# Residual block on eight cores: from the tenth tile on, h and y are transposed by DMA instead of by TensorE

## The chip, the cores and the metric

The kernel runs on the 8 cores of one Trainium2 chip. Each core takes one half of one of the four sequences; no data passes between cores. The metric is the device time in microseconds of the slowest core. Engines are PE (TensorE), DVE (VectorE), ACT (ScalarE), POOL (GpSimd) and SP (SyncE, which only issues DMA here).

## The reference

For every sequence (8192 rows of 1024) one layer is computed:

```python
mod = c @ w_ada[l] + b_ada[l]
shift, scale, gate = jnp.split(mod, 3, axis=-1)
h = rms_norm(x, norm_g[l]) * (1.0 + scale[:, None, :]) + shift[:, None, :]
proj = h @ w_in[l]                       # q|k|v|u of 512 columns each, z of 1024
q = rms_norm(proj[..., :o1].reshape(B, S, N_HEADS, HEAD_DIM), q_norm_g[l])
k = rms_norm(proj[..., o1:o2].reshape(B, S, N_HEADS, HEAD_DIM), k_norm_g[l])
a_out = chunk_attention(q, k, v, rel_bias[l])          # own chunk of 64 and 8 to the left, 8 heads of 64
p_out = multiscale_pool(u, w_pool[l], pool_scale[l])   # trailing means over 2, 4, 8, 16 rows
y = jnp.concatenate([a_out, p_out], axis=-1) * jax.nn.silu(z)
x = x + gate[:, None, :] * (y @ w_out[l])
```

## The kernel before

A core works through 36 tiles of 128 rows: tiles 0 to 3 are the halo (keys and values only), tiles 4 to 35 are its own. The program is written by hand, one instruction list per engine, with semaphores between them. The main loop has the same form on each engine: in step s, tile a = s is projected, tile b = s - 1 goes through attention, tile c = s - 2 is turned and multiplied by W_out (`stages`, `emitted`), and nxt = s + 1 is prepared. Steps run from 4 to 37; the last two have no tile a.

What one step holds on PE, in order: `scores(b, 0)`, the q and k projections, `scores(b, 1)`, `pv(b, 0)`, `turn_y(c)`, the v and u projections, `scores(b, 2)`, `pv(b, 1)`, `outp(c, 0)`, `turn_q`, `scores(b, 3)`, `pv(b, 2)`, `outp(c, 1)`, `turn_k`, `turn_h(nxt)`, `scores(b, 4)`, `pv(b, 3)`, the two z projections, `conv` (the pooling as banded matrices), `pv(b, 4)`. Projections and output are chains of 8 matmuls of 128x512 (L360, L462); scores are L418, PV is L441.

PE multiplies by a stationary operand with the contracted dimension on the partitions, so h and y must be turned: `turn_h` (L342) and `turn_y` (L450) are 8 transposes of 128x128 each, written to a PSUM bank, which ACT then copies to SBUF: `copy_hT` (L581) to hT, `copy_yT` (L642) to yT (a part of the tensor `late`, as is yb, the y before the turn). h is made by DVE (`scale_h` L721, `shift_h` L725, into hb) one step ahead. y is made by DVE: `y_att` (L796, L797, L800) at the start of step s for tile s - 2, `y_pool` (L778) one step earlier.

Four PSUM banks are shared by all of these; a dictionary `held` remembers whose reader must have finished before a bank is taken again, and `take` waits for it. The scores have two banks of their own (Sc) and PV accumulates in two more (O). DVE adds the bias to the scores of groups 2 to 4 (`add_bias`, L785), ACT takes their exponential (`expo`, L636; groups 0 and 1 L633), and `pv` of the group waits for that. SP issues all loads (`load_x` L245, the tile for the norm; `load_xr` L254, the same rows for the residual), POOL the stores (L992) from the buffers xr, of which there are three, so that an xr load waits for a store.

Of the kernel before, what the change touches and what calls it, by code (L numbers as in the profile page):

```python
# [16 lines left out]
NHALO = 4  # L17
# [7 lines left out]
NYT = 4  # L25
# [4 lines left out]

BQ, BK, BYT, BV, BU, BO0, BQT, BKT, BO1, BHT, BZ0, BZ1, BCV = 1, 3, 0, 2, 0, 2, 1, 3, 0, 2, 1, 3, 2

# [24 lines left out]

    "y_turned", "yT_set", "out_mm", "out_set",
)


def build_program():
# [28 lines left out]
    with ExitStack() as st:  # L91
# [116 lines left out]
        def out_bank(j, n):  # L208
            return (BO1, BO0)[n] if j in (5, 7) else (BO0, BO1)[n]


        @block.sync
        def _(sp):
# [104 lines left out]
            load_xr(NHALO)  # L318
            load_xr(NHALO + 1)
            load_xr(NHALO + 2)  # L320
            for j in range(10, NT + 3):
                if 10 < j < NT:
                    load_x(j)
                if NHALO <= j - 3 < NT:
                    load_xr(j - 3)


        @block.tensor
        def _(pe):
# [56 lines left out]
            def conv(j):  # L386
                if j == NHALO:
                    pe.wait_ge(S["band_in"], 16 * 4)
                Acur, Aprv = (Ac0, Ap0) if j == NHALO else (Ac, Ap)
                pe.wait_ge(S["u_set"], nu(j))  # L390
                take(BCV)
                for g in range(4):
                    gs = slice(g * 128, (g + 1) * 128)
                    pe.matmul(bank[BCV][:, gs], lhsT=Acur[:, gs], rhs=ub[j % 3][:, gs], start=True, stop=False)
                    m = pe.matmul(bank[BCV][:, gs], lhsT=Aprv[:, gs], rhs=ub[(j - 1) % 3][:, gs], start=False, stop=True)
                m.then_inc(S["conv_mm"], 1)
                held[BCV] = ("ypool_set", no(j))

# [55 lines left out]
            def outp(j, n):  # L454
                b = out_bank(j, n)
                if n == 0:
# [45 lines left out]
            proj(NHALO - 1, 3, BU, "u_mm", "u_set", 1)  # L502
            turn_k(NHALO - 1)
            for s in range(NHALO, STEPS):
# [4 lines left out]
                if a is not None:  # L509
                    pe.wait_ge(S["hT_set"], a + 1)  # L510
                    proj(a, 0, BQ, "q_mm", "qn_set", no(a))
                    proj(a, 1, BK, "k_mm", "kn_set", a + 1)
                if b is not None:
                    scores(b, 1)
                    pv(b, 0)
                if c is not None:
                    turn_y(c)
                if a is not None:
                    proj(a, 2, BV, "v_mm", "v_set", no(a))
                if b is not None and not outs:  # L520
# [42 lines left out]
        def _(act):  # L563
            def stats(j):
                act.wait_ge(S["x_in%d" % (j % XR)], 16 * (j // XR + 1))
                if j >= 2:
                    act.wait_ge(S["h_turned"], j - 1)
# [15 lines left out]
            def copy_v(j):  # L583
                act.wait_ge(S["v_mm"], j + 1)
                if no(j) > 2:

                    act.wait_ge(S["pv_mm"], unit(j - 2, 4))
                act.activation(out=Vaug[:, j % NSLOT, :, 0:64], in_=bank[BV][:, :].rearrange("p (h d) -> p h d", d=64), func=AF.Copy).then_inc(S["v_set"], 1)

            def copy_u(j):  # L590
                act.wait_ge(S["u_mm"], nu(j))
                if nu(j) > 3:
                    act.wait_ge(S["conv_mm"], nu(j) - 3)
                act.activation(out=ub[j % 3][:], in_=bank[BU][:, :], func=AF.Copy).then_inc(S["u_set"], 1)

# [12 lines left out]
            def tanh_z(j, zi):  # L608
                b = (BZ0, BZ1)[zi]
                act.wait_ge(S["z%d_mm" % zi], no(j))  # L610
# [69 lines left out]
            for s in range(NHALO, STEPS):  # L680
# [3 lines left out]
                if a is not None:  # L684
                    square_q(a)
                    square_k(a)
                if c is not None:
                    copy_yT(c)
# [14 lines left out]
                if a is not None:  # L703
                    copy_kT(a)
                if nxt is not None:
                    copy_hT(nxt)
# [10 lines left out]
        def _(dve):  # L717
# [400 lines left out]
```

## Time and profile before

| | us |
|---|---|
| median of 3 runs | 775.5 (774.69 to 853.92) |
| the profiled execution, slowest core's whole time | 773.91 |
| span of its slowest core (core 1) | 772.3 |
| spans of the 8 cores | 764.8 to 772.3 |

| engine | busy us | share of the span |
|---|---|---|
| PE | 672.3 | 87% |
| DVE | 507.1 | 66% |
| ACT | 445.5 | 58% |
| POOL | 235.7 | 31% |

A timeline row gives the start of a group of instructions, its duration, the engine, the line, what is written from what, and how many instructions it has. PE's matmuls overlap, so what a group costs PE is the distance from its start to the start of the next, not the duration of its record. The first 200 us hold the setup (conditioning, weights) and the halo; from there on the steps repeat.

### The profile page before, as it was taken

To read this page: it belongs to the slowest core of one execution; us is meant where nothing else is said; L and a number is where in the kernel's file an instruction comes from. 1 tells how busy PE (TensorE), PEld (TensorE's weight loads), DVE (VectorE), ACT (ScalarE), POOL (GpSimd) and SP (SyncE) were. 2 spreads that over 40 slices of the span, in tenths; PEclk is the share of its full clock that TensorE was granted. 3 is DMA by queue.
4 is the path that set the end of the run, shared out by engine and by line. 5 is a ranking of instruction groups with operands and counts; after the bars stand their busy time and mean duration, and the time that the engine had idled before them with its cause. 6 is when DMAs were issued, how large, how long until landed. Compare 5 with 4: busy or idle time off the path is not lost.

```text
span 772.3 us, 17452 instructions; the slowest of 8 cores (764.8 to 772.3 us)
## 1 busy us (share of the span) xinstructions
PE 672.3 (87%) x5828; PEld 358.5 (46%) x5828; DVE 507.1 (66%) x652; ACT 445.5 (58%) x746; POOL 235.7 (31%) x248
## 2 busy tenths in 40 slices
PE   0147776977999999999999999999999999999963
PEld 0013533434555555555555555555555555555531
DVE  4557267677676777677777776776777777777541
ACT  0135445555565666666666666666666666666541
POOL 1104132345333333333333333333333333332200
PEclk9758989998999999999999999999999999999977
DMA  7999468023233222222222222222222222111101
GB/s 239 278 333 314 173 210 280 21 90 138 68 124 137 84 84 83 84 82 84 83 84 83 83 83 83 83 84 83 84 83 84 83 83 84 55 57 56 57 27 55
DMA packets 26108, 86.11 MB, mean 112 GB/s; under 512 B 3491, under 2 KB 4003, under 8 KB 25894
## 3 DMA queue, kind: packets, MB, share of 16 engines
q1 hardware_dynamic: 21414, 68.22, 27.1%
q0 software_dynamic: 4608, 16.78, 5.3%
q8 instruction: 50, 0.82, 0.4%
q14 instruction: 36, 0.29, 0.1%
HBM read 68.21 MB, written 16.78 MB: 110 GB/s over the span
## 4 chain that ended last, share of the span: by engine, by line
PE 76%; DMA 7%; DVE 5%; issue 3%; ACT 3%; SPq 2%; POOL 2%; DVEq 0%; ACTq 0%; POOLq 0%
PE bank L360 42%; PE bank L462 14%; PE O L441 7%; PE Sc L418 6%; DMA sb_shared<-w_ada 2%; DMA sb_xt<-xo 2%; PE bank L450 2%; DMA sb_xt<-xh 2%; PE bank L342 2%; SPq L225 1%; DVE sb_shared L785 1%; POOL sb_rq L976 1%; ACT sb_shared L636 1%; DVE sb_hb L725 1%; DMA sb_xr<-w_ada 1%
## 5 line engine op out<-in xcount | busy, mean ns | idle before, releaser
L360 PE MATMUL bank<-sb_Wb,sb_hT 128*128 128x512 bf16 x1608 | 378.1, 388 | 12.8 <-ACT sb_Wb L649 3.6
L360 PEld LDWEIGHTS bank<-sb_Wb,sb_hT 128*128 128x128 bf16 x1608 | 152.6, 99 | 192.0 <-issue 31.2
L636 ACT ACTIVATE sb_shared<-sb_shared 128x1024 bf16<-128x1024 f32 x96 | 101.4, 1057 | 115.0 <-DVE sb_shared L785 114.9
L785 DVE TENSOR_TENSOR sb_shared<-Sc,sb_biasT 128x1024 f32<-128x1024 f32 x96 | 117.2, 1221 | 36.4 <-PE Sc L418 35.8
L462 PE MATMUL bank<-sb_Wob,sb_late 128*128 128x512 bf16 x512 | 123.9, 387 | 1.4 <-ACT sb_late L642 1.4
L633 ACT ACTIVATE sb_shared<-Sc,sb_bcol 128x256 bf16<-128x256 f32 x256 | 100.1, 477 | 13.2 <-PE Sc L418 13.2
L771 DVE SCALAR_TENSOR_TENSOR sb_shared<-sb_shared,bank 128x512 f32<-128x512 f32 x64 | 43.8, 688 | 85.6 <-ACT sb_shared L613 85.6
L976 POOL TENSOR_TENSOR sb_rq<-sb_ssq,sb_mhalf 128x8 f32<-128x8 f32 x32 | 79.1, 2471 | 61.3 <-DVE sb_ssq L736 61.3
L987 POOL MEMSET sb_shared<- 64x256 bf16 x64 | 19.4, 303 | 239.9 <-ACT sb_shared L633 239.9
L441 PE MATMUL O<-sb_Vaug,sb_shared 128*128 128x65 bf16 x1280 | 68.4, 196 | 12.8 <-ACT sb_shared L636 6.3
L982 POOL TENSOR_TENSOR sb_rq<-sb_ssq,sb_mhalf 128x8 f32<-128x8 f32 x36 | 72.5, 2013 | 18.1 <-DVE sb_ssq L742 18.1
L418 PE MATMUL Sc<-sb_qT,sb_kT 64*128 64x128 bf16 x1280 | 64.6, 221 | 12.2 <-ACT sb_shared L633 6.6
L462 PEld LDWEIGHTS bank<-sb_Wob,sb_late 128*128 128x128 bf16 x512 | 46.7, 99 | 50.1 <-issue 5.8
L808 DVE TENSOR_TENSOR sb_xr<-bank,sb_xr 128x512 f32<-128x512 f32 x64 | 44.3, 692 | 38.2 <-PE bank L462 38.1
L992 POOL DMA_DIRECT2D out<-sb_xr x32 | 19.8, 620 | 148.0 <-DVE sb_xr L808 148.0
L441 PEld LDWEIGHTS O<-sb_Vaug,sb_shared 128*128 128x128 bf16 x1280 | 51.1, 98 | 28.5 <-issue 19.4
L418 PEld LDWEIGHTS Sc<-sb_qT,sb_kT 64*128 64x128 bf16 x1280 | 36.8, 95 | 50.2 <-issue 42.5
L613 ACT ACTIVATE sb_shared<-bank 128x512 f32<-128x512 f32 x64 | 37.5, 589 | 35.4 <-PE bank L360 35.4
L725 DVE TENSOR_TENSOR sb_hb<-sb_xt,sb_shift 128x1024 bf16<-128x1024 f32 x36 | 48.1, 1337 | 0.6 <-DVE sb_shift L866 0.2
L570 ACT ACTIVATE sb_hb<-sb_xt 128x1024 bf16<-128x1024 f32 x36 | 39.0, 1083 | 16.0 <-DMA sb_xt<-xo 8.6
L721 DVE SCALAR_TENSOR_TENSOR sb_xt<-sb_xt,sb_rstd,sb_gs 128x1024 f32<-128x1024 f32 x36 | 45.9, 1276 | 0.0
L642 ACT ACTIVATE sb_late<-bank 128x1024 bf16<-128x1024 bf16 x32 | 32.7, 1023 | 21.9 <-PE bank L450 21.9
(72 smaller groups left out, 661.4 us busy)
## 6 DMA issues: line engine op xcount, KB each, us to landing
sb_xt<-xo SPq DMA_DIRECT2D x32, 512.0 KB, 4.7
sb_xr<-xo SPq DMA_DIRECT2D x32, 512.0 KB, 3.5
out<-sb_xr POOLq DMA_DIRECT2D x32, 512.0 KB, 3.0
sb_shared<-w_in SPq DMA_DIRECT2D x18, 512.0 KB, 12.0
sb_shared<-w_ada SPq DMA_DIRECT2D x16, 512.0 KB, 13.4
sb_xr<-w_ada SPq DMA_DIRECT2D x8, 512.0 KB, 6.3
sb_xr<-w_out SPq DMA_DIRECT2D x8, 512.0 KB, 4.3
sb_xt<-xh SPq DMA_DIRECT2D x4, 512.0 KB, 13.9
```

The lines of the kernel that those rows point to most:

```text
L360: m = pe.matmul(bank[b][:, :], lhsT=hT[j % 3][:, kc, :], rhs=Wb[:, kc, n * 512:(n + 1) * 512], start=(kc == 0), stop=(kc == 7))
L418: m = pe.matmul(S_[:, par, i * 128:(i + 1) * 128], lhsT=kT[rows, slot, hh, :], rhs=qT[j % 2][rows, hh, :], start=True, stop=True)
L441: m = pe.matmul(O[:, par, hh * 128:hh * 128 + 65], lhsT=pT[(unit(j, u) - 1) % NPT][:, k * 128:(k + 1) * 128], rhs=Vaug[:, slot, 2 * hh + p ...
L462: m = pe.matmul(bank[b][:, :], lhsT=yT[j % NYT][:, kc * 128:(kc + 1) * 128], rhs=Wob[:, kc, n * 512:(n + 1) * 512], start=(kc == 0), stop= ...
L633: e = act.activation(out=pT[n % NPT][:, par * 512 + i * 256:par * 512 + (i + 1) * 256], in_=S_[:, par, i * 256:(i + 1) * 256], func=AF.Exp ...
L636: act.activation(out=pT[n % NPT], in_=sbb[(biased(j, u) - 1) % 2], func=AF.Exp).then_inc(S["p_set"], 1)
L721: dve.scalar_tensor_tensor(out=xt[j % XR][:], in0=xt[j % XR][:], scalar=r, in1=gs_row[:], op0=ALU.mult, op1=ALU.mult).then_inc(S["h_scaled ...
L725: dve.tensor_tensor(out=hb[j % 2][:], in0=xt[j % XR][:], in1=shift_row[:], op=ALU.add).then_inc(S["h_set"], 1)
L785: dve.tensor_tensor(out=sbb[(n - 1) % 2], in0=S_[:].rearrange("p a b -> p (a b)"), in1=biasT[:, u - 2, :], op=ALU.add).then_inc(S["s_biase ...
L808: dve.tensor_tensor(out=xs, in0=bank[b][:, :], in1=xs, op=ALU.add).then_inc(S["out_set"], 1)
L976: pool.tensor_tensor(out=rq[0][:], in0=ssq[0][:], in1=mhalf[:], op=ALU.pow).then_inc(S["q_r"], 1)
L982: pool.tensor_tensor(out=rq[1][:], in0=ssq[1][:], in1=mhalf[:], op=ALU.pow).then_inc(S["k_r"], 1)
```

## The change

From tile 9 on (`TDMA = 9`) `turn_h` and `turn_y` are left out on PE, and `copy_hT` and `copy_yT` on ACT. SP issues a `dma_start_transpose` in the place of each: from hb to hT, from yb to yT, 128x1024 in bf16 (256 KB) with its completion on four new semaphores (hT_in0, hT_in1, yT_in0, yT_in1). PE waits for these where it waited for hT_set and yT_set; ACT's `stats` (which writes hb) and DVE's `y_pool` (which writes yb) wait for them where they waited for PE's transposes. q and k are still turned on PE. SP's list is now written by steps, with the y turn first, then the h turn, then the loads of x and of the residual rows.

In every step with one output tile or more, `pv(b, 2)` moves from behind `scores(b, 3)` to behind `scores(b, 4)`, and `pv(b, 3)` from before the first z projection to between the two. The banks are assigned anew from tile 9 on (`LATER`).

```diff
-BQ, BK, BYT, BV, BU, BO0, BQT, BKT, BO1, BHT, BZ0, BZ1, BCV = 1, 3, 0, 2, 0, 2, 1, 3, 0, 2, 1, 3, 2
+TDMA = 9
+BQ, BK = 1, 3
+BYT, BQT, BKT, BHT = 0, 1, 3, 2
+FIRST = {"v": 2, "u": 0, "out0": 2, "out1": 0, "z0": 1, "z1": 3, "conv": 2}
+LATER = {"v": 0, "u": 2, "out0": 0, "out1": 2, "z0": 1, "z1": 0, "conv": 2}
@@ sync
-            load_xr(NHALO + 1)
-            load_xr(NHALO + 2)
-            for j in range(10, NT + 3):
-                if 10 < j < NT:
-                    load_x(j)
-                if NHALO <= j - 3 < NT:
-                    load_xr(j - 3)
+            def turn_y(j):
+                sp.wait_ge(S["yatt_set"], no(j))
+                sp.wait_ge(S["ypool_set"], no(j))
+                sp.wait_ge(S["out_mm"], 2 * (no(j) - NYT))
+                sp.dma_start_transpose(out=yT[j % NYT].rearrange("p (a b) -> p a b", b=128), in_=yb[j % 2]).then_inc(S["yT_in%d" % (j % 2)], 16)
+            def turn_h(j):
+                sp.wait_ge(S["h_set"], j + 1)
+                sp.wait_ge(S["z1_mm"], no(j - 3))
+                sp.dma_start_transpose(out=hT[j % 3][:], in_=hb[j % 2][:]).then_inc(S["hT_in%d" % (j % 2)], 16)
+            for s in range(6, STEPS):
+                if by_dma(s - 2):
+                    turn_y(s - 2)
+                if by_dma(s + 1) and s + 1 < NT:
+                    turn_h(s + 1)
+                if s + 5 < NT:
+                    load_x(s + 5)
+                if s - 1 < NT:
+                    load_xr(s - 1)
@@ tensor
-                    pe.wait_ge(S["hT_set"], a + 1)
+                    if by_dma(a):
+                        pe.wait_ge(S["hT_in%d" % (a % 2)], turned(a))
+                    else:
+                        pe.wait_ge(S["hT_set"], a + 1)
-                if c is not None:
+                if c is not None and not by_dma(c):
                     turn_y(c)
                     scores(b, 3)
-                    pv(b, 2)
+                    if not outs:
+                        pv(b, 2)
-                if nxt is not None:
+                if nxt is not None and not by_dma(nxt):
                     turn_h(nxt, h_bank(nxt))
                     scores(b, 4)
-                    pv(b, 3)
+                    pv(b, 2)
                 for j in gated(s):
-                    proj(j, 4, BZ0, "z0_mm", "z0_set", no(j))
+                    proj(j, 4, at("z0", j), "z0_mm", "z0_set", no(j))
+                    if b is not None and outs:
+                        pv(b, 3)
-                    proj(j, 5, BZ1, "z1_mm", "z1_set", no(j))
+                    proj(j, 5, at("z1", j), "z1_mm", "z1_set", no(j))
+                if b is not None and a is None:
+                    pv(b, 3)
```

On PE, the first half of a step of before, from the second group of scores to the first output chain (hT2 is the turned h, `late` the tensor with y and yT):

```order
L418 MATMUL Sc<-sb_qT0,sb_kT 128x128 x8
L441 MATMUL O<-sb_Vaug,sb_shared 128x65 x8
L450 MATMUL bank0<-sb_ident,sb_late 128x128 x8
L360 MATMUL bank2<-sb_Wb,sb_hT2 128x512 x8
L360 MATMUL bank0<-sb_Wb,sb_hT2 128x512 x8
L418 MATMUL Sc<-sb_qT0,sb_kT 128x128 x8
L441 MATMUL O<-sb_Vaug,sb_shared 128x65 x8
L462 MATMUL bank2<-sb_Wob,sb_late 128x512 x8
```

The same place after the change:

```order
L447 MATMUL Sc<-sb_qT0,sb_kT 128x128 x8
L470 MATMUL O<-sb_Vaug,sb_shared 128x65 x8
L388 MATMUL bank0<-sb_Wb,sb_hT2 128x512 x8
L388 MATMUL bank2<-sb_Wb,sb_hT2 128x512 x8
L447 MATMUL Sc<-sb_qT0,sb_kT 128x128 x8
L470 MATMUL O<-sb_Vaug,sb_shared 128x65 x8
L493 MATMUL bank0<-sb_Wob,sb_late 128x512 x8
```

The transposes on L450 are gone from between PV and the v projection; v, u and the output have changed banks.

On PE, the second half of the same step, from `turn_q` to the z projections, before:

```order
L368 MATMUL bank1<-sb_ident,sb_qkn2 128x128 x4
L418 MATMUL Sc<-sb_qT0,sb_kT 128x128 x8
L441 MATMUL O<-sb_Vaug,sb_shared 128x65 x8
L462 MATMUL bank0<-sb_Wob,sb_late 128x512 x8
L383 MATMUL bank3<-sb_ident,sb_qkn3 128x128 x4
L342 MATMUL bank2<-sb_ident,sb_hb0 128x128 x8
L418 MATMUL Sc<-sb_qT0,sb_kT 128x128 x8
L441 MATMUL O<-sb_Vaug,sb_shared 128x65 x8
L360 MATMUL bank1<-sb_Wb,sb_hT2 128x512 x8
L360 MATMUL bank3<-sb_Wb,sb_hT2 128x512 x8
```

After:

```order
L396 MATMUL bank1<-sb_ident,sb_qkn2 128x128 x4
L447 MATMUL Sc<-sb_qT0,sb_kT 128x128 x8
L493 MATMUL bank2<-sb_Wob,sb_late 128x512 x8
L411 MATMUL bank3<-sb_ident,sb_qkn3 128x128 x4
L447 MATMUL Sc<-sb_qT0,sb_kT 128x128 x8
L470 MATMUL O<-sb_Vaug,sb_shared 128x65 x8
L388 MATMUL bank1<-sb_Wb,sb_hT2 128x512 x8
L470 MATMUL O<-sb_Vaug,sb_shared 128x65 x8
L388 MATMUL bank0<-sb_Wb,sb_hT2 128x512 x8
```

The transposes on L342 are gone, the PV group that stood behind the first scores stands behind the second, and the next one stands between the z projections.

On SP, from before, loads alternate, each residual load waiting for a store:

```order
L245 DMA sb_xt<-xo 128x1024 [waits h_set]
L254 DMA sb_xr<-xo 128x1024 [waits out_st1]
L245 DMA sb_xt<-xo 128x1024 [waits h_set]
L254 DMA sb_xr<-xo 128x1024 [waits out_st2]
L245 DMA sb_xt<-xo 128x1024 [waits h_set]
```

After the change, the list of one step in the steady part (`sb_late<-sb_late` is y, `sb_hT<-sb_hb` is h):

```order
L268 DMA sb_xr<-xo 128x1024 [waits out_st2]
L338 DMA_TRANSPOSE sb_late<-sb_late 128x8x128 [waits yatt_set,ypool_set,out_mm]
L343 DMA_TRANSPOSE sb_hT<-sb_hb 128x8x128 [waits h_set,z1_mm]
L259 DMA sb_xt<-xo 128x1024 [waits h_set]
L268 DMA sb_xr<-xo 128x1024 [waits out_st0]
```

The two transposes stand ahead of the loads, in the same queue.

## Rows read from the trace of the kernel before

**Rows 1.** The page: span, then busy time, share and instructions of each engine.
```profile
span 772.3 us, 17452 instructions; the slowest of 8 cores (764.8 to 772.3 us)
...
PE 672.3 (87%) x5828; PEld 358.5 (46%) x5828; DVE 507.1 (66%) x652; ACT 445.5 (58%) x746; POOL 235.7 (31%) x248
```

**Rows 2.** Windows: start:end, length, busy us (instructions) per engine, PEclk, DMA share, GB/s.
```profile
165.00:185.00 20.00, 15.29 (x136) 8.58 (x134) 16.38 (x18) 10.15 (x20) 12.32 (x8) 0.86 0.18 60
...
505.00:525.00 20.00, 19.88 (x197) 11.05 (x196) 13.87 (x19) 13.48 (x23) 6.67 (x7) 1.00 0.25 82
...
745.00:772.00 27.00, 13.51 (x80) 5.83 (x78) 7.04 (x10) 4.19 (x4) 1.06 (x2) 0.75 0.10 39
```

**Rows 3.** Waits of PE on other engines' results, 400 to 700 us: total, times, longest.
```profile
PE O L441 <- ACT sb_shared L636: 0.7, 2, 0.4
```

**Rows 4.** PE timeline, one tile's step: start us, us, engine line op, count.
```profile
505.69 0.40 PE L418 MATMUL Sc<-sb_qT,sb_kT 64*128 64x128 bf16 x8
506.02 3.63 PE L360 MATMUL bank<-sb_Wb,sb_hT 128*128 128x512 bf16 x16
...
510.17 0.61 PE L450 MATMUL bank<-sb_ident,sb_late 128*128 128x128 bf16 x8
510.61 3.62 PE L360 MATMUL bank<-sb_Wb,sb_hT 128*128 128x512 bf16 x16
...
514.75 1.89 PE L462 MATMUL bank<-sb_Wob,sb_late 128*128 128x512 bf16 x8
...
516.79 0.40 PE L418 MATMUL Sc<-sb_qT,sb_kT 64*128 64x128 bf16 x8
517.31 0.41 PE L441 MATMUL O<-sb_Vaug,sb_shared 128*128 128x65 bf16 x8
517.57 1.89 PE L462 MATMUL bank<-sb_Wob,sb_late 128*128 128x512 bf16 x8
...
519.52 0.61 PE L342 MATMUL bank<-sb_ident,sb_hb 128*128 128x128 bf16 x8
520.06 0.40 PE L418 MATMUL Sc<-sb_qT,sb_kT 64*128 64x128 bf16 x8
...
524.90 0.40 PE L418 MATMUL Sc<-sb_qT,sb_kT 64*128 64x128 bf16 x8
```

**Rows 5.** DVE timeline, same step, the next and the last.
```profile
507.86 0.69 DVE L800 TENSOR_TENSOR sb_late<-sb_yraw,sb_rden 128x512 bf16<-128x512 f32 x1
...
513.25 1.22 DVE L725 TENSOR_TENSOR sb_hb<-sb_xt,sb_shift 128x1024 bf16<-128x1024 f32 x1
...
516.82 0.69 DVE L808 TENSOR_TENSOR sb_xr<-bank,sb_xr 128x512 f32<-128x512 f32 x1
...
517.81 1.22 DVE L785 TENSOR_TENSOR sb_shared<-Sc,sb_biasT 128x1024 f32<-128x1024 f32 x1
...
526.72 0.69 DVE L800 TENSOR_TENSOR sb_late<-sb_yraw,sb_rden 128x512 bf16<-128x512 f32 x1
...
756.16 0.69 DVE L800 TENSOR_TENSOR sb_late<-sb_yraw,sb_rden 128x512 bf16<-128x512 f32 x1
```

**Rows 6.** ACT timeline, same step: the copy of the turned y.
```profile
510.93 1.02 ACT L642 ACTIVATE sb_late<-bank 128x1024 bf16<-128x1024 bf16 x1 [0.53 <-PE bank L450]
```

**Rows 7.** DMA issues: out<-in, queue, count, KB each, median us from issue to landing.
```profile
sb_xt<-xo SPq DMA_DIRECT2D x32, 512.0 KB, 4.7
sb_xr<-xo SPq DMA_DIRECT2D x32, 512.0 KB, 3.5
out<-sb_xr POOLq DMA_DIRECT2D x32, 512.0 KB, 3.0
...
sb_yraw<-wpl SPq DMA_DIRECT2D x1, 256.0 KB, 11.7
```

**Rows 8.** PE timeline, the last tile's output.
```profile
757.21 1.01 PE L450 MATMUL bank<-sb_ident,sb_late 128*128 128x128 bf16 x8 [2.16 <-DVE sb_late L800]
759.65 5.26 PE L462 MATMUL bank<-sb_Wob,sb_late 128*128 128x512 bf16 x16 [1.43 <-ACT sb_late L642]
```

More of the change, by code:

```diff
@@ L200, in emitted, with by_dma, turned, at @@
             return (s - 2,) if s - 2 < NT else ()
+        def by_dma(j):
+            return j >= TDMA
+        def turned(j):
+            return 16 * ((j - TDMA) // 2 + 1)
+        def at(name, j):
+            return (LATER if by_dma(j) else FIRST)[name]
         def h_bank(j):
@@ L390, in conv @@
                 pe.wait_ge(S["u_set"], nu(j))
-                take(BCV)
+                b = at("conv", j)
+                take(b)
                 for g in range(4):
                     gs = slice(g * 128, (g + 1) * 128)
-                    pe.matmul(bank[BCV][:, gs], lhsT=Acur[:, gs], rhs=ub[j % 3][:, gs], start=True, stop=False)
-                    m = pe.matmul(bank[BCV][:, gs], lhsT=Aprv[:, gs], rhs=ub[(j - 1) % 3][:, gs], start=False, stop=True)
+                    pe.matmul(bank[b][:, gs], lhsT=Acur[:, gs], rhs=ub[j % 3][:, gs], start=True, stop=False)
+                    m = pe.matmul(bank[b][:, gs], lhsT=Aprv[:, gs], rhs=ub[(j - 1) % 3][:, gs], start=False, stop=True)
                 m.then_inc(S["conv_mm"], 1)
-                held[BCV] = ("ypool_set", no(j))
+                held[b] = ("ypool_set", no(j))
             def scores(j, u):
@@ L455, in outp @@
                 b = out_bank(j, n)
-                if n == 0:
+                if n == 0 and by_dma(j):
+                    pe.wait_ge(S["yT_in%d" % (j % 2)], turned(j))
+                elif n == 0:
                     pe.wait_ge(S["yT_set"], no(j))
@@ L501, in _ @@
                     fold_pool()
[L502 removed]
+            proj(NHALO - 1, 3, at("u", NHALO - 1), "u_mm", "u_set", 1)
             turn_k(NHALO - 1)
@@ L565, in stats @@
                 act.wait_ge(S["x_in%d" % (j % XR)], 16 * (j // XR + 1))
-                if j >= 2:
+                if by_dma(j - 2):
+                    act.wait_ge(S["hT_in%d" % (j % 2)], turned(j - 2))
+                elif j >= 2:
                     act.wait_ge(S["h_turned"], j - 1)
@@ L587, in copy_v @@
                     act.wait_ge(S["pv_mm"], unit(j - 2, 4))
-                act.activation(out=Vaug[:, j % NSLOT, :, 0:64], in_=bank[BV][:, :].rearrange("p (h d) -> p h d", d=64), func=AF.Copy).then_inc(S["v_set"], 1)
+                act.activation(out=Vaug[:, j % NSLOT, :, 0:64], in_=bank[at("v", j)][:, :].rearrange("p (h d) -> p h d", d=64), func=AF.Copy).then_inc(S["v_set"], 1)
             def copy_u(j):
@@ L593, in copy_u @@
                     act.wait_ge(S["conv_mm"], nu(j) - 3)
-                act.activation(out=ub[j % 3][:], in_=bank[BU][:, :], func=AF.Copy).then_inc(S["u_set"], 1)
+                act.activation(out=ub[j % 3][:], in_=bank[at("u", j)][:, :], func=AF.Copy).then_inc(S["u_set"], 1)
             def square_q(j):
@@ L608, in tanh_z @@
             def tanh_z(j, zi):
-                b = (BZ0, BZ1)[zi]
+                b = at(("z0", "z1")[zi], j)
                 act.wait_ge(S["z%d_mm" % zi], no(j))
@@ L686, in _ @@
                     square_k(a)
-                if c is not None:
+                if c is not None and not by_dma(c):
                     copy_yT(c)
@@ L704, in _ @@
                     copy_kT(a)
-                if nxt is not None:
+                if nxt is not None and not by_dma(nxt):
                     copy_hT(nxt)
@@ L728, in halo_v @@
                 dve.wait_ge(S["v_mm"], j + 1)
-                dve.tensor_scalar(out=Vaug[:, j, :, 0:64], in0=bank[BV][:, :].rearrange("p (h d) -> p h d", d=64), scalar1=hv[:, 0:1], scalar2=None, op0=ALU.mult).then_inc(S["v_halo"], 1)
+                dve.tensor_scalar(out=Vaug[:, j, :, 0:64], in0=bank[at("v", j)][:, :].rearrange("p (h d) -> p h d", d=64), scalar1=hv[:, 0:1], scalar2=None, op0=ALU.mult).then_inc(S["v_halo"], 1)
                 dve.tensor_copy(out=Vaug[:, j, :, 64:65], in_=hv[:, 0:1].unsqueeze(1).to_broadcast([128, 8, 1])).then_inc(S["vone_set"], 1)
@@ L764, in gate_z @@
             def gate_z(j, zi):
-                b = (BZ0, BZ1)[zi]
+                b = at(("z0", "z1")[zi], j)
                 dve.wait_ge(S["z%d_t" % zi], no(j))
@@ L775, in y_pool @@
                 dve.wait_ge(S["z1_set"], no(j))
-                if no(j) > 2:
+                if by_dma(j - 2):
+                    dve.wait_ge(S["yT_in%d" % (j % 2)], turned(j - 2))
+                elif no(j) > 2:
                     dve.wait_ge(S["y_turned"], no(j) - 2)
-                dve.tensor_tensor(out=yb[j % 2][:, 512:1024], in0=bank[BCV][:, :], in1=sz[j % 2][:, 512:1024], op=ALU.mult).then_inc(S["ypool_set"], 1)
+                dve.tensor_tensor(out=yb[j % 2][:, 512:1024], in0=bank[at("conv", j)][:, :], in1=sz[j % 2][:, 512:1024], op=ALU.mult).then_inc(S["ypool_set"], 1)
             def add_bias(j, u):
```

12 lines of the change are left out of this document (6 added, 6 removed).

## The prediction

> **What bounds the kernel now.** I read the page's head first, then the windows, then the waits of PE, then the timeline of one step on PE, and beside it those of DVE and ACT. The page shows PE busy in 87% of the span and no other engine above 66% [rows 1]. The windows say where the missing 13% are: a window of the steady part has 19.88 of 20 us of PE at a granted clock of 1.00, the upper level of 2.4 GHz, while the setup and the last 27 us have gaps and a clock of 0.86 and 0.75 [rows 2]. In the 300 us from 400 to 700, PE waited 0.7 us for others [rows 3]. So in the steady part every microsecond taken from PE's list comes off the time, as long as nothing that it needs is late.
>
> One step, from one first group of scores to the next, lasts 524.90 - 505.69 = 19.21 us [rows 4]. The reader is to see in the same rows what a group costs: not its record's length but the distance to the next start.
>
> **What is removed.** The eight transposes of y take 510.61 - 510.17 = 0.44 us of PE, those of h 520.06 - 519.52 = 0.54 us [rows 4]. Both go for tiles 9 to 35, 27 tiles: 27 x 0.44 = 11.9 us and 27 x 0.54 = 14.6 us, together 26.5 us. ACT loses two copies of about 1.02 us a tile [rows 6], which is no gain by itself, but its later work of the step comes about 0.9 us earlier, so ACT is no limit for the shorter step.
>
> **What the moved PV groups bring.** Scores of a group take 506.02 - 505.69 = 0.33 us of PE, so the ones that start at 516.79 are done with it at 517.12, but the PV group behind them starts at 517.31 [rows 4]: 0.19 us lost a step. The moved group has a whole output chain ahead of it, and the next one a projection. I take 0.19 x 27 = 5.1 us as a gain; bounds 0 (a gap of the issue that reappears elsewhere) and 5.1.
>
> What can take some of it back is the bias chain of DVE. `scores(b, 4)` needs the bias of group 3 done. Before, the first output chain starts at 514.75, DVE starts the residual at 516.82, the bias at 517.81, and ends it at 519.03, a microsecond ahead of the scores at 520.06 [rows 4, 5]. From that output chain to these scores PE will have 5.31 us less the turn of h (0.54), the PV group (517.57 - 517.31 = 0.26) and the gap (0.19), 4.32 us; DVE needs 519.03 - 514.75 = 4.28 us [rows 4, 5]. The margin is 0.04 us. I book 0.05 us a step, 1.4 us, with 0 and 0.3 us (8 us) as bounds.
>
> **What is added: two DMA transposes of 256 KB a tile.** No row of before has one. The questions are when they may start, when PE needs them, and how long one takes.
>
> For y: DVE has it ready at 507.86 + 0.69 = 508.55, 2.86 us behind the step's start, and in the next step at 526.72 + 0.69 = 527.41, 2.51 us behind 524.90 [rows 4, 5]. PE needs it at the first output chain, 514.75 - 505.69 = 9.06 us before, 8.62 us without the turn of y [rows 4]. So the DMA has 5.8 to 6.1 us from the end of DVE's instruction to the start of the chain. What is queued behind PE's wait is the rest of the step, 9.4 us of work, so each microsecond that y is late lengthens the step by one.
>
> For h: it is ready at 513.25 + 1.22 = 514.47, 8.78 us into the step [rows 5], and needed 0.33 us into the next one, which starts at 19.21 - 0.44 - 0.54 - 0.19 + 0.05 = 18.09 us. That leaves 9.6 us; h is covered wherever y is.
>
> How long a transpose takes is bounded by the nearest rows. The loads and stores of 512 KB, twice the bytes, land 3.0, 3.5 and 4.7 us after their issue; the one transfer of 256 KB, in the crowded setup, took 11.7 us [rows 7]. Ends: 3.0 and 11.7 us. The DMA share is 0.25 in the steady part [rows 2], and in SP's new list the turn of y meets nothing of its own step: the loads are issued behind the turn of h, past 8.78 us, and land in 3.5 to 4.7, ahead of the next y. So I take the upper end of the uncrowded rows, 4.7 us, about 1.1 us inside the time that y has. A lower value brings nothing more. SP has four issues a step and waits for h with the loads behind it; the x load is for a tile four steps ahead and the residual rows for the next step, so nobody misses them.
>
> The Trainium skill, in "Advanced Engine Details and Errata", section X-Bar Transpose, states that on trn2 transposing DMAs are as fast as regular ones. By that rule the transfer lands at or under the 3.0 us of the store row and the sum stays as it is; the rule against it is among the rivals.
>
> **The tail.** The last y is ready at 756.16 + 0.69 = 756.85 [rows 5], is turned and copied, and its output starts at 759.65 [rows 8]: 2.80 us. With 4.7 us by DMA this is 1.9, say 2 us longer. The step before it starts its output 8 us in, since it waits for exponentials, so its y is covered.
>
> **Sum.** 11.9 + 14.6 + 5.1 - 1.4 - 2 = 28.2 us less. Against the profiled execution's 773.9 this is 745.7; the median of the runs shown is 1.6 us above it, 775.5, so 747.3 us.
>
> **Rivals.**
>
> A, the forecast: y lands within 5.8 us. 747 us. With the whole 5.1, no bias wait and no loss in the tail it is 775.5 - 31.6 = 743.9, and 741 leaves something for what the shorter ACT list may give; with neither PV gain nor free bias chain (-5.1, -6.6) it is 759, so its own range is 741 to 759. Chance 0.55.
>
> B, y is somewhat late. A landing of 5.9 to 7.5 us makes each of some 26 steps 0.1 to 1.7 us longer: 750 to 791 us, 768 in the middle. For it: a transpose reorders elements and need not run at a copy's rate; the transfer must cover issue, move and completion in the 5.8 us. Against it: half the bytes of a load that takes 3.5. Chance 0.18, of which 0.06 under 760.
>
> C, slower: the eight 128x128 blocks of a transpose go one behind the other. The step is then y's landing plus 2.7 us ahead of it and 9.4 behind it. It decides from the landing at which 28 us are eaten by the lateness, (28.2 + 15.5) / 26 = 1.7 us late, a landing of about 7.5 us, for slower by more than 2%. At the 11.7 us of the one 256 KB row it is 5.9 us late, 26 x 5.9 = 153 us, 901 us in all, and PE, waiting in every step, could fall to the lower clock as it does in the last window (0.75) [rows 2], which would cost more. For it: nothing in this trace shows that a turned transfer is spread as a load is. Against it: each transfer has all 16 DMA engines with a share of 0.25 in use. Chance 0.19. The Trainium skill, in "VectorE: DVE Perf Modes", section The three transpose paths, gives 1309 ns for one 128x128 block by the DMA crossbar; an estimate from it with eight in a row is 10.5 us, 4.7 late, some 870 us. The mechanism and its chance stand without it.
>
> D, the time comes back as another wait: the bias chain of DVE, with 0.04 us of margin, or the new bank order holds PE. At 0.3 to 0.6 us a step this is 8 to 16 us: 755 to 763 us. For it: the margin. Against it: in the old step, banks and ACT have slack of a microsecond or so, and ACT gets less to do. Chance 0.08, of which 0.02 under 760.
>
> **How the numbers follow.** A measurement of this kernel tells 2% (15.5 us) from no change, so faster ends at 760 and slower begins at 791. Faster: 0.55 + 0.06 + 0.02 = 0.63. Within 2%: 0.12 + 0.06 = 0.18. Slower: C, 0.19. The range takes in A, B and D, 741 to 792, and leaves out C.
>
> **What the changed kernel's profile would show.** If I am right: a step of 18.1 us at a clock of 1.00; PE with 19.8 of 20 us busy; no rows for the transposes of h and y beyond the first nine tiles; no wait of the output chain on a DMA; the two transposes landing in 3 to 5.8 us. B and C would show as a wait of the output chain (its first group) on the DMA of `late`, the same in every step, and C with a landing beyond 7.5 us and perhaps a lower clock. D would show as waits of the scores on L785's successor or of a projection on a bank's reader. The prediction is wrong if the landing of y exceeds 5.8 us from DVE's end, and by 26 us for each microsecond.

## The result and the profile after

| | before | after |
|---|---|---|
| median, us | 775.5 shown ahead of the prediction; 778.1 with the run beside the changed kernel | 751.96 (750.88 to 849.14, 4 runs) |
| profiled execution, us | 773.91 | 750.88 |
| its slowest core's span | 772.3 | 749.4 |

The ratio is 0.9689, with a 95% interval of 0.9634 to 0.9744: about 24 us or 3.1% less. In some executions of a kernel the cores of one die show a lower granted clock and the time is 20 to 100 us longer (the 849.14 above); the ratios leave them out. The forecast was 747.3 us with a range of 741 to 792.

The page of the changed kernel, busy time and instructions of each engine, its DMA packets, and PE's line of the output chains (L462 before; count | busy us, mean ns | idle before it and its releaser):

```profile
PE 649.0 (87%) x5396; PEld 335.6 (45%) x5396; DVE 505.1 (67%) x652; ACT 398.3 (53%) x692; POOL 226.1 (30%) x248
...
DMA packets 83128, 100.21 MB, mean 134 GB/s; under 512 B 60515, under 2 KB 61027, under 8 KB 82918
...
L493 PE MATMUL bank<-sb_Wob,sb_late 128*128 128x512 bf16 x512 | 124.2, 387 | 6.3 <-DMA sb_late<-sb_late 5.9
```

PE's busy time fell by 23 us while its share stayed 87%. What is new is a wait of 5.9 us, in two places, for a DMA ahead of the output chains (L493), and 57,000 more packets under 512 bytes.

The windows of the steady part and the waits of PE from 300 to 700 us, as [rows 2, 3] show them for before (there the waits are those from 400 to 700 us):

```profile
500.00:520.00 20.00, 19.97 (x183) 10.33 (x182) 15.22 (x21) 12.43 (x24) 7.24 (x8) 1.00 0.45 119
...
720.00:749.00 29.00, 13.73 (x88) 5.87 (x88) 7.71 (x10) 3.17 (x3) 1.35 (x3) 0.68 0.22 69
```

```profile
PE Sc L447 <- DVE sb_shared L828: 0.4, 1, 0.4
```

PE has 19.97 of 20 us, the clock is 1.00 (2.4 GHz), and other engines held it for 0.4 us in 400 us. The DMA engines' share went from 0.25 to 0.45 in these windows (0.38 in the next 20 us), with room left. The last 29 us are at a clock of 0.68, where before had 0.75.

One step of PE, the same view as [rows 4]:

```profile
514.65 0.40 PE L447 MATMUL Sc<-sb_qT,sb_kT 64*128 64x128 bf16 x8
...
518.87 0.42 PE L470 MATMUL O<-sb_Vaug,sb_shared 128*128 128x65 bf16 x8
519.13 3.61 PE L388 MATMUL bank<-sb_Wb,sb_hT 128*128 128x512 bf16 x16
...
523.27 1.89 PE L493 MATMUL bank<-sb_Wob,sb_late 128*128 128x512 bf16 x8
...
527.38 0.39 PE L411 MATMUL bank<-sb_ident,sb_qkn 128*128 128x128 bf16 x4
527.80 0.40 PE L447 MATMUL Sc<-sb_qT,sb_kT 64*128 64x128 bf16 x8
...
532.90 0.40 PE L447 MATMUL Sc<-sb_qT,sb_kT 64*128 64x128 bf16 x8
```

From 514.65 to 532.90 the step has 18.25 us, where it had 19.21 and the prediction said 18.09. Behind `pv(b, 0)` (518.87) the v and u projections start at once (519.13): the turn of y is gone. The transposes at 527.38 are those of k; the last scores follow 0.42 us later, where before the turn of h followed 0.23 us later (519.29 to 519.52).

What SP does in that step; a row is start, duration, line, out<-in:

```profile
517.62 1.24 SPq L338 DMA_TRANSPOSE sb_late<-sb_late  x1
523.50 1.94 SPq L343 DMA_TRANSPOSE sb_hT<-sb_hb  x1
```

and how long such a DMA takes from its issue to its landing: the first two rows are from the view of the tile hT (the least, the median and the most), the third is the median for y, from the list of DMA issues:

```profile
L343 SPq DMA_TRANSPOSE sb_hT<-sb_hb x27: 1232/1232/2415, 200.4 to 687.6; - x27
...
DMA to landing us min/median/max: 3.1/3.1/3.8
...
sb_late<-sb_late SPq DMA_TRANSPOSE x27, 3.1
```

DVE ended y at 516.75 + 0.69 = 517.44 us (row below), SP issued the transpose at 517.62, and at 3.1 us it landed at 520.7, 2.6 us ahead of the output chain at 523.27. So the cost that the prediction was least sure of is hidden.

```profile
516.75 0.69 DVE L843 TENSOR_TENSOR sb_late<-sb_yraw,sb_rden 128x512 bf16<-128x512 f32 x1
```

The chain that ended last shows the tail, where nothing hides the DMA (start, duration, what):

```profile
731.78 0.70 DVE sb_late L843
732.65 3.04 DMA sb_late<-sb_late
...
736.02 6.01 PE bank L493 x16
```

### The profile page after: what moved, and what is told of

It is laid out like the page before. It is cut to its first block, busy times and chain, and to the rows that moved or that the text cites. A ratio compares the mean times of both kernels' runs of the same rounds, so it can differ in the third digit from the quotient of the medians.

```text
span 749.4 us, 16480 instructions; the slowest of 8 cores (740.9 to 749.4 us)
## 1 busy us (share of the span) xinstructions
PE 649.0 (87%) x5396; PEld 335.6 (45%) x5396; DVE 505.1 (67%) x652; ACT 398.3 (53%) x692; POOL 226.1 (30%) x248
## 4 chain that ended last, share of the span: by engine, by line
PE 76%; DMA 8%; DVE 4%; issue 4%; ACT 3%; SPq 3%; POOL 2%; DVEq 0%; ACTq 0%; POOLq 0%
PE bank L388 42%; PE bank L493 16%; PE Sc L447 7%; PE O L470 6%; DMA sb_shared<-w_ada 2%; DMA sb_xt<-xo 2%; DMA sb_xt<-xh 2%; SPq L239 2%; PE O L511 1%; DMA sb_xr<-w_ada 1%; PE bank L424 1%; PE bank L423 1%; PE bank L411 1%; DMA sb_late<-sb_late 1%; PE bank L396 1%
## 5 line engine op out<-in xcount | busy, mean ns | idle before, releaser
L388 PEld LDWEIGHTS bank<-sb_Wb,sb_hT 128*128 128x128 bf16 x1608 | 149.2, 99 | 186.8 <-issue 31.3
L493 PE MATMUL bank<-sb_Wob,sb_late 128*128 128x512 bf16 x512 | 124.2, 387 | 6.3 <-DMA sb_late<-sb_late 5.9
L1019 POOL TENSOR_TENSOR sb_rq<-sb_ssq,sb_mhalf 128x8 f32<-128x8 f32 x32 | 79.0, 2470 | 60.4 <-DVE sb_ssq L777 60.4
L493 PEld LDWEIGHTS bank<-sb_Wob,sb_late 128*128 128x128 bf16 x512 | 46.3, 99 | 58.6 <-issue 11.5
L1025 POOL TENSOR_TENSOR sb_rq<-sb_ssq,sb_mhalf 128x8 f32<-128x8 f32 x36 | 64.3, 1786 | 18.5 <-DVE sb_ssq L783 18.5
L470 PEld LDWEIGHTS O<-sb_Vaug,sb_shared 128*128 128x128 bf16 x1280 | 52.6, 98 | 24.9 <-issue 8.9
L789 DVE TENSOR_TENSOR sb_qkn<-bank,sb_rq 128x512 bf16<-128x512 f32 x32 | 22.1, 692 | 32.5 <-POOL sb_rq L1019 32.5
```

The lines of the kernel that those rows point to most:

```text
L388: m = pe.matmul(bank[b][:, :], lhsT=hT[j % 3][:, kc, :], rhs=Wb[:, kc, n * 512:(n + 1) * 512], start=(kc == 0), stop=(kc == 7))
L470: m = pe.matmul(O[:, par, hh * 128:hh * 128 + 65], lhsT=pT[(unit(j, u) - 1) % NPT][:, k * 128:(k + 1) * 128], rhs=Vaug[:, slot, 2 * hh + p ...
L1019: pool.tensor_tensor(out=rq[0][:], in0=ssq[0][:], in1=mhalf[:], op=ALU.pow).then_inc(S["q_r"], 1)
L1025: pool.tensor_tensor(out=rq[1][:], in0=ssq[1][:], in1=mhalf[:], op=ALU.pow).then_inc(S["k_r"], 1)
```

## The experiments

Ratios are to runs of the kernel before on the same chip. Each edit is to the changed kernel, or to e1 where so said.

**e1: the banks of before for all tiles.** In steps 9 and 10 of the changed kernel PE's timeline shows a wait that before did not have; this is step 9's, between the turn of y and the v projection:

```profile
218.47 0.61 PE L479 MATMUL bank<-sb_ident,sb_late 128*128 128x128 bf16 x8
220.34 3.61 PE L388 MATMUL bank<-sb_Wb,sb_hT 128*128 128x512 bf16 x16 [1.26 <-ACT sb_late L683]
```

v already has its new bank 0 from tile 9 on, but tiles 7 and 8 still have their y turned into bank 0 on PE (BYT), so v waits for ACT's copy, 1.26 us here and 1.32 in step 10 (by the starts 1.4 to 1.5: 1.87 instead of 0.44). The edit:

```diff
-LATER = {"v": 0, "u": 2, "out0": 0, "out1": 2, "z0": 1, "z1": 0, "conv": 2}
+LATER = FIRST
```

> The changed kernel, with the banks of before (the assignment FIRST) for all tiles. My theory: the new assignment has one bad seam. In steps 9 and 10 y is still turned on PE into bank 0, and v, now also in bank 0, waits for ACT's copy (1.26 and 1.32 us); with the old banks this goes, about 3 us less than the changed kernel (748 to 750 us), and the steady step stays 18.25 us. Rival: the rotation is needed in the steady part; then v or the second z projection waits for a bank's reader in every step, 0.2 us or more, and the time is 5 us or more above the changed kernel.

750.34 us median (747.8 in the lowest run), ratio 0.9666 (0.9626 to 0.9706). The step is 18.25 us as before the edit, and the seam is closed, v starting 0.44 us behind the turn of y:

```profile
221.68 0.61 PE L479 MATMUL bank<-sb_ident,sb_late 128*128 128x128 bf16 x8
222.12 3.62 PE L388 MATMUL bank<-sb_Wb,sb_hT 128*128 128x512 bf16 x16
```

The medians differ by 1.6 us, half of the 3 expected, and the intervals overlap: the trace shows the wait gone, the time alone does not show its amount. From the turn of q in step 8 to that in step 10 the changed kernel's profiled execution has 48.26 us (202.47 to 250.73), e1's 44.61 (205.68 to 250.29), 3.7 us less. The rotation of the banks is not needed: the rival falls.

**e2 and e3: h alone, y alone by DMA.** e2 leaves the turn of y on PE (and its copy on ACT), e3 that of h; both with moved PV groups and the banks of e1. The edit, in all places where `by_dma` is asked:

```diff
+        def h_dma(j):
+            return j >= TDMA      # e3: False
+        def y_dma(j):
+            return False          # e3: j >= TDMA
```

> Only h goes by DMA; y is turned on PE and copied by ACT as before; PV groups moved, banks FIRST. If each transpose taken from PE is worth its distance in the timeline, the step is 0.44 us longer than with both (18.7 us), 27 x 0.44 = 12 us above e1: 760 to 762 us. Rival: ACT's copy of y costs nothing and PE's own wait for the bias chain (0.19 us a step) takes its place, so that y by DMA is worth less, and this run is within 5 us of e1.

> Only y goes by DMA; h is turned on PE; PV groups moved, banks FIRST. By distances alone 27 x 0.54 = 14.6 us above e1. But the turn of h stands just ahead of the scores that wait 0.19 us for DVE's bias in the changed kernel, and would cover that wait: then 0.35 us a step, 9.5 us above e1, 757 to 760 us, and no wait of the scores on DVE.

e2: 758.9 and 762.1 us in two of its five runs (the other three lie at 810.78 and above, and there is no ratio), a step of 18.70 us. e3: 759.92 us, ratio 0.9802 (0.977 to 0.9834), a step of 18.60 us (501.15 to 519.75). In e2 the turn of y comes once a step:

```profile
502.72 0.61 PE L485 MATMUL bank<-sb_ident,sb_late 128*128 128x128 bf16 x8
...
521.42 0.61 PE L485 MATMUL bank<-sb_ident,sb_late 128*128 128x128 bf16 x8
```

In e3 the turn of h is between the turn of k and the last scores, and no wait for DVE is left:

```profile
513.88 0.39 PE L417 MATMUL bank<-sb_ident,sb_qkn 128*128 128x128 bf16 x4
514.10 0.61 PE L376 MATMUL bank<-sb_ident,sb_hb 128*128 128x128 bf16 x8
514.65 0.40 PE L453 MATMUL Sc<-sb_qT,sb_kT 64*128 64x128 bf16 x8
```

So y by DMA is worth its whole 0.44 us a step (0.45 by these steps), and h only 0.35 of its 0.54, as expected: what followed it starts later instead. In time, e3 is 9.6 us above e1, e2 some 8.6 to 11.8.

**e5 and e9: what the last scores wait for.** In e1 they start 0.41 us behind the turn of k. e5 moves the scaling of q behind the bias of group 3 on DVE; e9 leaves DVE alone and puts the PV group of group 2 ahead of the last scores. Both on e1:

```diff
 e5, DVE, from tile 9 on
                     residual(outs[0], 0)
-                if a is not None:
+                if a is not None and a < TDMA:
                     scale_qT(a)
                 ...
                     add_bias(b, 3)
+                if a is not None and a >= TDMA:
+                    scale_qT(a)
 e9, PE, from tile 9 on
+                    if by_dma(b):
+                        pv(b, 2)
                     scores(b, 4)
-                    pv(b, 2)
+                    if not by_dma(b):
+                        pv(b, 2)
```

> e1 with one DVE instruction moved: from tile 9 on the scaling of the turned q (0.39 us from its start to the next) stands behind the bias of group 3 instead of ahead of it. If the last scores' 0.19 us in every step is the bias chain of DVE, the bias ends 0.39 us sooner, the wait goes, and the step falls from 18.25 to 18.06 us: 5 us below e1, 743 to 745. Rival: the 0.19 us is issue time of PE, or another reader takes its place; then the time is that of e1.

> e1 with one PE group moved: from tile 9 on the PV group of group 2 stands between the turn of k and the last scores, not behind them. Two theories for the 0.41 us from the turn of k to the last scores (0.22 where the turn of h follows): (a) 0.09 us of it is PE's own spacing when scores follow transposes (0.32 us also from the turn of q to its scores), and about 0.1 us is the wait for DVE's bias; then both go, 0.2 us a step, 5 us below e1, 744 to 746, and the step is 18.05 us. (b) the PV group pays the same 0.09 behind the transposes: 18.14 us, 3 us below e1.

e5: 747.31 us, ratio 0.9616 (0.9595 to 0.9637). e9: 746.22 us, 0.9620 (0.9604 to 0.9637). Both steps are 18.14 us, and neither reaches the 18.05 or 18.06 that the first reading gave; e5's median lies above the 743 to 745 expected. In e5 the bias of group 3 starts at 520.76, ahead of the scaling, and the scores follow the turn of k by 0.32 us:

```profile
522.20 0.39 PE L411 MATMUL bank<-sb_ident,sb_qkn 128*128 128x128 bf16 x4
522.52 0.40 PE L447 MATMUL Sc<-sb_qT,sb_kT 64*128 64x128 bf16 x8
```

```profile
520.76 1.22 DVE L828 TENSOR_TENSOR sb_shared<-Sc,sb_biasT 128x1024 f32<-128x1024 f32 x1
521.89 0.47 DVE L803 TENSOR_SCALAR sb_qT<-bank,sb_G 128x512 bf16<-128x512 bf16 x1
```

In e9 the PV group follows the turn of k by 0.22 us, and the scores follow the PV group by 0.35, where a projection follows a PV group by 0.25 or 0.26 (508.23 to 508.48):

```profile
505.59 0.39 PE L411 MATMUL bank<-sb_ident,sb_qkn 128*128 128x128 bf16 x4
505.81 0.42 PE L470 MATMUL O<-sb_Vaug,sb_shared 128*128 128x65 bf16 x8
506.16 0.40 PE L447 MATMUL Sc<-sb_qT,sb_kT 64*128 64x128 bf16 x8
```

So of the 0.19 us above the 0.22, 0.10 was DVE's bias and 0.09 is PE's own: scores behind transposes or behind PV start 0.09 us later than other matmuls do, wherever these rows show it. e9's theory (b) holds; (a) is right on the two parts of the 0.19 us but not that both go.

**e4, e8 and e12: the moved PV groups.** e8 is the kernel before with the two moves alone; e4 is e1 with both undone; e12 is e1 with the second undone. e12's edit:

```diff
                     scores(b, 4)
                     pv(b, 2)
+                    pv(b, 3)
...
-                    if b is not None and outs:
-                        pv(b, 3)
                     proj(j, 5, at("z1", j), "z1_mm", "z1_set", no(j))
...
-                if b is not None and a is None:
-                    pv(b, 3)
```

> The kernel before with nothing changed but the places of the two PV groups. The prediction booked 0.19 us a step for it, 27 to 29 steps: 5 us below before, 770 us. Rival: the 0.19 us is PE's issue and reappears behind the next group: no change.

> e1 with the two PV groups in their old places. My theory: the group behind the scores of group 3 waits for its exponential 0.19 us a step and more, now that PE comes sooner, but the later output chain gives the bias chain its time, so that the 0.19 us ahead of the last scores go: together 0 to 0.3 us a step, 0 to 8 us above e1. Rival (the prediction's term of 5.1 us taken whole): 5 us above e1 and the wait of the last scores still there.

> e1 with only the second of the two PV moves undone: the group of group 3 stands directly behind that of group 2, ahead of both z projections. e4, with both undone, lost 0.49 us a step and showed two waits on ACT's exponential, 0.27 and 0.35 us. In e1 the exponential of group 3 ends about 0.36 us behind the place this gives the group, so if each move hides its own wait, the step is 0.3 to 0.4 us longer than e1's 18.25: 8 to 11 us above e1, 758 to 761. Rival: the first move alone is enough, since it pushes everything behind it 0.26 us back: within 3 us of e1.

e8: 769.63 us, ratio 0.9924 (0.9905 to 0.9942), a step of 19.04 us (504.48 to 523.52); 6 us less, where 5.1 were booked. e4: 763.01 us, 0.9846 (0.9815 to 0.9878), 12.7 us above e1 with a step of 18.74 us, where at most 8 were expected: my reading missed. e12: 764.66 us, 0.9859 (0.9831 to 0.9888), a step of 18.75 us, 14 us above e1 where 8 to 11 were expected. In e4 PE waits twice for the exponential:

```profile
511.80 0.40 PE L447 MATMUL Sc<-sb_qT,sb_kT 64*128 64x128 bf16 x8
512.40 0.41 PE L470 MATMUL O<-sb_Vaug,sb_shared 128*128 128x65 bf16 x8 [0.21 <-ACT sb_shared L672]
...
514.70 0.40 PE L447 MATMUL Sc<-sb_qT,sb_kT 64*128 64x128 bf16 x8
515.38 0.42 PE L470 MATMUL O<-sb_Vaug,sb_shared 128*128 128x65 bf16 x8 [0.28 <-ACT sb_shared L672]
```

0.27 us at the first group (512.40 less 511.80 + 0.33) and 0.35 at the second (515.38 less 514.70 + 0.33). In e12 the first wait is gone and the second is the larger for it, 517.53 - 516.76 - 0.26 = 0.51 us:

```profile
516.76 0.43 PE L470 MATMUL O<-sb_Vaug,sb_shared 128*128 128x65 bf16 x8
517.53 0.42 PE L470 MATMUL O<-sb_Vaug,sb_shared 128*128 128x65 bf16 x8 [0.34 <-ACT sb_shared L674]
```

In the kernel before, the PV group of group 3 had no wait, and the 0.54 us turn of h stood just ahead of the last scores; the exponential ended at 519.18 + 1.06 = 520.24 us, 0.15 ahead of that PV group:

```profile
519.18 1.06 ACT L636 ACTIVATE sb_shared<-sb_shared 128x1024 bf16<-128x1024 f32 x1 [2.01 <-DVE sb_shared L785]
```

```profile
520.39 0.43 PE L441 MATMUL O<-sb_Vaug,sb_shared 128*128 128x65 bf16 x8
```

So taking the turn away uncovers ACT's exponential; the second move covers it with a z projection. With both transposes on DMA, undoing it costs 0.5 us a step, 13 to 14 us, more than half of the whole gain; the first move alone gives none of it. The second move alone was not run.

**e6, e7 and e11: how much delay the transposes bear.** e6 and e7 put one and two more transposes of 256 KB, into a buffer that nobody reads, ahead of the y transpose and wait for each to land; e11 puts one ahead of the h transpose (on e1).

```diff
+                for k in range(1):            # e7: 2 in place of each 1
+                    i = 1 * (j - TDMA) + k
+                    if i > 0:
+                        sp.wait_ge(S["junk_in"], 16 * i)
+                    sp.dma_start_transpose(out=junk[:], in_=Wob[:, 0, :]).then_inc(S["junk_in"], 16)
+                sp.wait_ge(S["junk_in"], 16 * 1 * (j - TDMA + 1))
                 sp.dma_start_transpose(out=yT[j % NYT]...
```

> The changed kernel with one more transpose of 256 KB (into a buffer that nobody reads) that must land before the y transpose is issued, in every step from 11 on. The y transpose was issued at 517.62 us and landed 3.1 us later, 2.6 us ahead of its chain at 523.27. One more of 3.1 us and its wait makes y 0.6 to 1.0 us late in each of some 26 steps: 767 to 778 us. Rival: the slack is larger or smaller, if the landing shown is not what PE waits for: no change, or 80 us more.

> The same with two more transposes, one after the other. The second adds its full 3.1 to 3.3 us in each of 26 steps, 80 to 88 us above e6: 850 to 865 us. If PE's gap of 4 us lowers its granted clock, it is more than that, and the windows show a clock under 1.00.

> e1 with one more transpose of 256 KB that must land ahead of the h transpose in every step (for y the same delay cost 1.3 us a step, e6). h has 9.6 us by the prediction and lands in 3.1, so 6.5 us are spare and a delay of 3.2 us costs nothing: 748 to 751 us. If the order of SP's queue mattered (loads behind the turn of h, 3 us later), x or the residual rows would be late and PE would show waits on them: 755 or more.

e6: 786.65 us, ratio 1.0139 (1.0112 to 1.0165). e7: 913.85 us, 1.1764 (1.1734 to 1.1794). e11: 750.03 us, 0.9658 (0.964 to 0.9676), the same as e1. SP's list in e6 shows the extra transpose landing in 3.1 us (514.33 to 517.44) and y issued then:

```profile
514.33 1.23 SPq L343 DMA_TRANSPOSE sb_junk<-sb_Wob  x1
517.44 1.23 SPq L345 DMA_TRANSPOSE sb_late<-sb_late  x1
```

and its PE waits for the y transpose in every step from 300 to 650 us (total, times, longest), 0.86 us on average:

```profile
PE bank L500 <- DMA sb_late<-sb_late: 15.5, 18, 2.4
```

e6 is 35 us above the changed kernel, more than the 767 to 778 us expected. The step from 511.22 to 530.40 us is 19.18 us, 0.93 longer, but its steps are uneven, 18.8 to 23.2 us by the starts of the turn of q: the 25 from 250.69 to 737.30 us take 19.46 on average where the changed kernel's take 18.27, some 30 us in all. The rest lies in the last two steps, where no work absorbs the 3.1 us: PE's waits for the DMA are 4.06 and 8.44 us there, 0.51 and 5.35 in the changed kernel. e7 costs 127 us more than e6, not 80 to 88; a lower clock was what the expectation named for more. The gap is in its timeline, and the granted clock of three stretches, ahead of it, within it and of the output chain behind it, in its windows:

```profile
510.04 0.42 PE L477 MATMUL O<-sb_Vaug,sb_shared 128*128 128x65 bf16 x8
514.57 3.16 PE L500 MATMUL bank<-sb_Wob,sb_late 128*128 128x512 bf16 x7 [4.11 <-DMA sb_late<-sb_late]
517.56 0.40 PE L403 MATMUL bank<-sb_ident,sb_qkn 128*128 128x128 bf16 x4
```

```profile
500.00:510.00 10.00, 9.95 (x84) 5.02 (x83) 7.41 (x11) 6.61 (x16) 4.56 (x4) 1.00 0.30 63
510.00:514.50 4.50, 0.47 (x12) 0.44 (x10) 2.07 (x3) 1.59 (x2) 0.92 (x3) 0.96 0.60 115
514.50:517.50 3.00, 2.93 (x7) 1.03 (x7) 0.00 (x0) 0.00 (x0) 0.00 (x0) 0.50 0.96 304
```

The output row has 7 matmuls of 8: the first one's record is missing. Its weight load starts at 514.16 us, and on the last output of before the first matmul starts 0.03 us behind its weight load (759.62, 759.65), so the chain started at about 514.19. PE stood still for 514.19 - 510.04 - 0.26 = 3.89 us; then the output chain took 517.56 - 514.19 = 3.37 us in place of 1.72, at a granted clock of 0.50, the lower level of 1.2 GHz, 1.65 us more; and the last scores wait 0.36 us longer. 3.89 + 1.65 + 0.36 = 5.9 us, which is the step's 24.14 us (501.69 to 525.83) less 18.25. In e6, with waits of 0.86 us on average and 2.4 at most, the clock from 300 to 650 us stays at 1.00.

**e10: e9, and the last tile's y on PE.**

```diff
+        def y_dma(j):
+            return TDMA <= j < NT - 1
```

> e9, and the last tile's y (tile 35) is turned on PE and copied by ACT as before. In the tail of the changed kernel PE starts the last output 3.55 us behind DVE's end; before it was 2.80 us. So 0.7 us below e9, less than a comparison can tell; the trace should show the 2.8 us again.

745.83 us, ratio 0.9614 (0.9598 to 0.963). PE's last output chains:

```profile
730.88 5.87 PE L502 MATMUL bank<-sb_Wob,sb_late 128*128 128x512 bf16 x15 [1.80 <-ACT sb_late L695]
```

The row has 15 matmuls of 16: here too the first one's record is missing. Its weight load starts at 730.48 us, so the output starts at about 730.51. DVE ended that y at 727.02 + 0.69 = 727.71, 2.80 us ahead: the 2.80 of before again, as expected, where the changed kernel has 3.55. The 0.75 us is less than the comparison with e9 can tell. By their medians e5, e9 and e10 are 4.6 to 6.1 us faster than the changed kernel; e10's interval ends at 0.963, just under the changed kernel's lower end of 0.9634, those of e5 and e9 at 0.9637.

## Why the prediction was right, and where it was not

**The bound and the direction.** That PE's list is the bound and that what is taken from it comes off the time held: PE's waits in the steady part are 0.4 us, and e2 adds to the time about what it adds to the list (e3 less, as said of h).

**The y transposes, 0.44 us x 27.** Right in size: e2's step is 0.45 us longer.

**The h transposes, 0.54 us x 27.** Mis-sized by 0.09 us a step, 2.4 us. I took the distances of before for the pieces left, but the turn of k is followed by scores now, and PE's spacing there is 0.32 us and not 0.23 (e5, e9).

**The bias chain.** The place was right, the price not: 0.05 us booked, 0.11 measured (e5: 18.25 to 18.14), another 1.6 us. DVE's side of the sum came out: the bias of group 3 ends at 526.33 + 1.22 = 527.55, 4.28 us behind the output chain at 523.27. PE's side was 4.43 us and not 4.32 (e5, 518.09 to 522.52), mostly because of that spacing. But the scores start at 527.80, 0.25 us behind the bias's end, and the working had nothing between DVE's end and PE's start; that turned a margin into a wait.

**The moved PV groups, 5.1 us.** Right for the kernel before, where they bring 6 us (e8). But this step saw only the gap of the first group in the old trace, took ACT for no limit, and did not ask what the turn of h covered: the exponential of group 3 ended 0.15 us ahead of its use. Its lower bound of 0 would have let the forecast stand without the moves, while e4 and e12 lose 13 to 14 us: the gain of the transposes hangs on the second move.

**The DMA's duration.** 4.7 us taken, bounds 3.0 and 11.7; it is 3.1 (3.1 to 3.8 for h). The slack of y, 5.8 to 6.1 us by the prediction, is 517.44 to 523.27, 5.83 us. The slope of 26 us for each microsecond is about right while gaps are short (e6's step above: 0.86 us late, 0.93 longer) and too low once the clock falls (e7). Rival B is excluded in the steady part, where no output chain waits for a DMA, and so is rival C at its price of 7.5 us and more. The window around the last y has no other transfer (66 GB/s for 4 us are some 264 KB):

```profile
732.00:736.00 4.00, 0.00 (x0) 0.01 (x1) 0.47 (x1) 0.00 (x0) 0.00 (x0) 0.50 0.34 66
```

A share of 0.34 of 16 engines over 4 us is 21.8 us of engine time in a transfer of 3.04 us, so at least 7 of the engines work on it; whether the eight blocks overlap the rows do not show. By the estimate from the Trainium skill's "VectorE: DVE Perf Modes", section The three transpose paths, the landing would be 10.5 us; the trace has 3.1, and the measurement decides. The Trainium skill's other page, "Advanced Engine Details and Errata", section X-Bar Transpose, says that such DMAs are as fast as regular ones: 256 KB land in 3.1 us where copies of 512 KB take 3.0 to 4.7, so the landing is no longer than a copy's; whether the rates are equal no run here shows.

**The bank order.** That banks have a microsecond or so of slack was said of the steady part and holds there. The seam between the two assignments was not looked at: 1.4 to 1.5 us of waiting for the copy in each of two steps, about 3 us, which the trace shows and e1 took away (3.7 us over these steps in the traces). Rival D so came true in small: with the bias chain some 6 us, under its 8 to 16.

**The tail.** Booked 2 us longer. The last output starts 0.75 us later behind DVE's end than before, and its 16 matmuls took 6.0 us where they took 5.26. But from the last y but one to the last, DVE's L797 and its successor L840, 17.83 us (737.59 to 755.42) became 14.48 (716.56 to 731.04): at the lower clock the turn of y cost PE more, and ACT's copy had stood ahead of an exponential that PE waited for. The other runs' traces bear this out in part: where y is turned on PE in that step (before, e8, e2) PE waits 2.78 us for the exponential, with y by DMA 1.26 to 1.32. Between the last two y there are 16.74 us in e2 and 14.62 in e1, which differ only in where y is turned, and 16.62 in e4, which differs from e1 only in the PV groups: so some 2 us come from each, though single traces of the runs with both changes range from 14.3 to 15.5. The step before the last was not quite covered: its output waits 0.51 us for the DMA. In sum the tail came out some 4 us better than booked.

**The sum.** 28.2 us were forecast against the profiled execution, 23.0 came. The step is 0.16 us longer over 27 steps (4.3 us), the seam costs 3 to 3.7, the tail gives back about 4, and the profiled core starts 1.5 us later (DVE's first y at 146.03 us, before at 144.58, in code that is the same): 4.8 to 5.5 us against the 5.2. That the median came within 5 us of the 747.3 is in part luck: the tail's 4 us, which were not foreseen, pay for about half of what the step and the seam lost, and without the second PV move, for which the forecast had no need, the time would have been 13 to 14 us higher.

## What to carry to other kernels

When a group of instructions leaves an engine that is the bound, look at what stood behind it waiting for another engine: the group was a cover, and its removal pays only if something else is moved into its place. In this kernel that move was worth more than either of the two transposes taken away. The DMA transpose of a 128x1024 bf16 tile was free here with 5.8 us between its input and its use, and no longer with another 3.1 us ahead of it; the first and last steps, and the seam between two assignments of buffers, must be looked at by themselves.

## What the runs showed of the hardware that was not expected

A DMA transpose costs SP 1.23 us to issue, at times up to 2.4, where nearly all loads cost it 0.33 to 0.53, and cuts its 256 KB into packets under 512 bytes (some 57,000 for 54 transposes, about 1,056 each); the ordinary transfers beside it land about as before (x 4.6 us, before 4.7; stores 3.0 both times; only the residual rows, now issued right behind x, 4.7 for 3.5). Scores, the matmuls of 64 rows, start 0.09 us later behind transposes or PV than other matmuls do (0.32 for 0.23, 0.35 for 0.26). Waits of 0.9 us on average in every step left the granted clock at 1.00 (e6); one of 3.9 us was followed by 3 us at 0.50 (e7).
